# Half of the weight loads of a hybrid block kernel issued by ScalarE's DMA queue

## The chip, the cores and the metric

The kernel runs as one program on all 8 cores of a Trainium2 chip. The time of an execution is that of its slowest core, in microseconds of the device. Each core handles 64 of the 256 tokens (cores 2c and 2c+1 take chunk c) and one half of the 2048 output columns; no core speaks to another. The names used below: TensorE (PE) does the matmuls, VectorE (DVE) and ScalarE (ACT) the elementwise work, SyncE (SP) issues transfers. SP and ACT each have a DMA queue of their own; the transfers of both are carried by the core's 16 DMA engines.

## What is computed

One layer of a block with two parallel branches, in float32, batch 1, sequence 256, width 2048:

```
h = rmsnorm(x, norm_w)
u = h @ w_in                      # (2048, 14848)
aq, ak, av, az, rq, rk, rv, rz, ga, gr = split_cols(u)
o_a = window_attention(aq, ak, av, q_norm_w, k_norm_w, sinks)   # 32 heads, 4 kv heads, 128 keys
o_r = retention(rq, rk, rv, ret_gn_w)                           # 8 heads, decaying, group norm
y_a = (o_a * silu(az)) @ w_br_attn
y_r = (o_r * silu(rz)) @ w_br_ret
merged = sigmoid(ga) * y_a + sigmoid(gr) * y_r
out = x + merged @ w_out
```

The weights dominate: of the 166 MB that a core reads, all but some 2.4 MB are weights, and each byte of them is used once.

## The kernel before, in words

**Units.** The weights are cut into 156 units of 1 MiB, numbered u = 0 to 155 in the order in which TensorE uses them. A unit is 128 partitions by 2048 floats, contiguous in memory. `UNITS` lists them: 4 deep ones (the k and v columns), 12 wide ones, then eight times one deep unit and 8 wide ones, then wide units only. The last 8 (u = 148 to 155) come from `w_out`, all others from `stream`. A wide unit is 8 matmuls of 512 columns (16 of 256 for the retention's values and for w_out). A deep one is first split by ACT (`w_hi`, `split_hi`) and DVE (`w_lo`, `split_lo`) into a high and a low part, and then multiplied in three passes, from u = 16 on for two token tiles.

**The ring.** Units lie in `w_raw`, a ring of 8 slots (`RING`): unit u goes to slot u % 8. A slot is free again when unit u - 8 has been used: `wide_done` counts the wide units that PE has finished, `deep_lo` the halves of deep units that DVE has split. `raw_loaded[slot]` counts landings.

**SP's program** (lines 298 to 338) is: x in pieces, two small tables, and `load_unit(u)` for all u in order. `load_unit` (line 300) waits until the slot is free and, from u = 3 (`IN_FLIGHT`), until unit u - 3 has landed; so at most three units are under way. The last unit is issued in four parts, each with a semaphore of its own. After unit Q_T_AT = 22 comes the small `decay` load, at the end the two stores of the output.

**The other engines** run one loop over u each (PE line 857, ACT line 389, DVE line 549). At PE's step u stand the matmuls of unit u, and behind them, at fixed steps, small work: transposes, scores, products for the retention (`U_AT`, 16 of them, lines 940 to 942). ACT's loop has no unit of its own; it holds only tasks at some steps, and most wait for PE or DVE to have reached the same step: `split_hi` of the deep unit u + 2, exponentials at SCORES_AT = 23 to 26, copies of transposes, the gates (line 378), the copies of every second retention product (line 466). Where a step has no task, ACT goes on at once.

Of the kernel before, what the change touches and what calls it, by code (L numbers as in the profile page):

```python
# [71 lines left out]
UNITS = [("deep", n) for n in range(DEEP_UNITS)] + [("wide", n) for n in range(_FIRST_WIDE)]  # L72
# [4 lines left out]
OUT_UNITS = STEPS  # L77
RING = 8
IN_FLIGHT = 3
W_SLOTS = 2  # L80
UNIT_ELEMS = DEEP_KT * NB

# [40 lines left out]
def hybrid_block_kernel(nc, x, stream, w_out, vectors, tables, decay, out):  # L123
# [33 lines left out]
    LAST = len(UNITS) - 1  # L157
# [6 lines left out]
    with ExitStack() as ctx:  # L164
# [19 lines left out]
        w_raw, _ = sb("w_raw", [P, RING, UNIT_ELEMS], r_ring)  # L184
# [80 lines left out]
        raw_loaded = [sem(f"raw_loaded{s}") for s in range(RING)]  # L265
        wide_done, wide_free = sem("wide_done"), [sem("wide_free0"), sem("wide_free1")]
# [28 lines left out]

        block = ctx.enter_context(nc.Block())

        @block.sync
        def _(sp):
            def load_unit(u):  # L300

                if u >= RING:
                    kind, n = UNITS[u - RING]
                    if kind == "wide":
                        sp.wait_ge(wide_done, n + 1)
                    else:
                        sp.wait_ge(deep_lo, 2 * (n + 1))
                if u >= IN_FLIGHT:
                    landed = u - IN_FLIGHT
                    sp.wait_ge(raw_loaded[landed % RING], 16 * (landed // RING + 1))  # L310
                src = stream[u] if u < len(UNITS) - OUT_UNITS else w_out[u - (len(UNITS) - OUT_UNITS)]
                if u < LAST:
                    sp.dma_start(w_raw[:, u % RING, :], src).then_inc(raw_loaded[u % RING], 16)
                    return

                for k in range(OUT_KT):
                    part = slice(k * UNIT_ELEMS // OUT_KT, (k + 1) * UNIT_ELEMS // OUT_KT)
                    sp.dma_start(w_raw[:, u % RING, part], src[:, part]).then_inc(last_loaded[k], 16)
# [8 lines left out]
                load_unit(u)  # L327
            sp.dma_start(x_s[:, 0, :], x[0:P, :]).then_inc(x_loaded[2], 16)
            for u in range(DEEP_UNITS, len(UNITS)):
                load_unit(u)  # L330
                if u == Q_T_AT:
                    sp.dma_start(decay_s[OWN, :], decay).then_inc(decay_loaded, 16)

# [14 lines left out]
        def _(act):  # L348
# [38 lines left out]
                h_hi(n, hT_own, 1)  # L387
            sum_squares(1)
            for u in range(len(UNITS)):
                if u in SPLIT_AT:  # L390
                    split_hi(SPLIT_AT[u])
                if u == RSTD_AT:
# [678 lines left out]
```

## Time and profile before

| | |
|---|---|
| time, median of 3 runs (lowest to highest) | 503.66 us (502.16 to 505.54) |
| profiled execution: its own time | 503.78 us |
| its span on the slowest core (core 2) | 502.0 us |
| spans of the 8 cores | 496.5 to 502.0 us |
| busy on core 2: PE, DVE, ACT | 396.6, 97.0, 71.9 us |
| moved by the DMA engines of core 2 | 166.54 MB, mean 332 GB/s |
| chain that ended last | DMA 84%, PE 13%, the rest 3% |
| weight units: issue to landing, median | 9.2 us |

Busy time is the time in which an engine executes. The chain is followed back from the last instruction, at each step to what released it. A DMA share of 1.00 says that the 16 DMA engines had packets under way all the time; the GB/s say what they moved.

### The profile page before, as it was taken

The numbers are of one execution on the slowest core, as the hardware profiler recorded it, in microseconds if no ns is written. First come the engines' busy times: TensorE is split into PE (matmuls) and PEld (weight loads), VectorE is DVE, ScalarE is ACT, GpSimd is POOL, SyncE is SP. The second block draws the span as 40 slices with busy tenths as digits, with TensorE's granted clock in tenths as the row PEclk, the third lists the DMA queues.
The fourth block names the chain that finished last, engine by engine and source line by source line (L and its number), as shares of the span: only waits on it lengthen the run. The fifth ranks groups of instructions, "written<-read, shape, count | busy, mean of one in ns | idle before, by whom it ended". The sixth has DMA issues, their size and how long they took to land.

```text
span 502.0 us, 4632 instructions; the slowest of 8 cores (496.5 to 502.0 us)
## 1 busy us (share of the span) xinstructions
PE 396.6 (79%) x1952; PEld 182.6 (36%) x1952; DVE 97.0 (19%) x176; ACT 71.9 (14%) x116; POOL 1.4 (0%) x6
## 2 busy tenths in 40 slices
PE   3589778899968977696959999998876676756676
PEld 2353242554515342342515534333323343212143
DVE  1654413442013110101004401011010021210100
ACT  1641210452021210101013211000010000000000
POOL 0000000000000000000000000000000000000000
PEclk9989989899997999898998999999999999999998
DMA  8999999999999999999999999999999999999995
GB/s 199 336 345 338 340 346 338 329 332 337 349 339 349 341 321 345 336 343 337 347 345 322 337 336 348 344 345 347 324 338 339 341 345 341 349 333 334 337 338 181
DMA packets 24068, 166.54 MB, mean 332 GB/s; under 512 B 2864, under 2 KB 3248, under 8 KB 4080
## 3 DMA queue, kind: packets, MB, share of 16 engines
q1 hardware_dynamic: 23984, 166.25, 98.1%
q8 instruction: 15, 0.25, 0.2%
q14 instruction: 5, 0.04, 0.0%
q0 software_dynamic: 64, 0.00, 0.0%
HBM read 165.98 MB, written 0.26 MB: 331 GB/s over the span
## 4 chain that ended last, share of the span: by engine, by line
DMA 84%; PE 13%; DVE 1%; SPq 1%; issue 1%; ACT 0%
DMA w_raw<-stream 81%; PE wide_acc L822 6%; DMA w_raw<-w_out 4%; PE wide_acc L847 1%; PE deep_acc L774 1%; PE deep_acc L776 1%; PE deep_acc L775 1%; PE deep_acc L940 1%; PE mis L926 1%; PE deep_acc L941 1%; PE deep_acc L942 1%; DVE w_lo L486 0%; ACT w_hi L357 0%; PE mis L744 0%; SPq L310 0%
## 5 line engine op out<-in xcount | busy, mean ns | idle before, releaser
L822 PE MATMUL wide_acc<-w_raw,hT_own 128*64 128x512 f32 x704 | 164.0, 605 | 16.8 <-DMA w_raw<-stream 16.8
L822 PEld LDWEIGHTS wide_acc<-w_raw,hT_own 128*64 128x64 f32 x704 | 46.3, 137 | 113.8 <-issue 80.6
L774 PE MATMUL deep_acc<-w_hi,hT_hi 128*128 128x512 f32 x80 | 38.7, 484 | 28.5 <-DVE w_lo L486 28.5
L486 DVE TENSOR_TENSOR w_lo<-w_raw,w_hi 128x1024 fp32r<-128x1024 f32 x24 | 28.5, 1222 | 125.4 <-ACT w_hi L357 125.3
L822 PE MATMUL wide_acc<-w_raw,grT 128*64 128x512 f32 x128 | 31.0, 604 | 18.0 <-DMA w_raw<-stream 17.9
L817 PE MATMUL wide_acc<-w_raw,uT 128*64 128x256 f32 x256 | 31.2, 385 | 17.5 <-DMA w_raw<-stream 17.5
L776 PE MATMUL deep_acc<-w_hi,hT_lo 128*128 128x512 f32 x80 | 36.9, 461 | 0.0
L775 PE MATMUL deep_acc<-w_lo,hT_hi 128*128 128x512 f32 x80 | 36.8, 460 | 0.0
L822 PE MATMUL wide_acc<-w_raw,gaT 128*64 128x512 f32 x128 | 31.0, 605 | 6.6 <-DMA w_raw<-stream 6.6
L357 ACT ACTIVATE w_hi<-w_raw 128x1024 fp32r<-128x1024 f32 x24 | 24.2, 1048 | 69.6 <-DMA w_raw<-stream 65.4
L774 PEld LDWEIGHTS deep_acc<-w_hi,hT_hi 128*128 128x128 f32 x80 | 18.4, 230 | 41.4 <-DVE w_lo L486 19.8
L817 PEld LDWEIGHTS wide_acc<-w_raw,uT 128*64 128x64 f32 x256 | 17.4, 136 | 31.5 <-DMA w_raw<-stream 21.4
L822 PEld LDWEIGHTS wide_acc<-w_raw,grT 128*64 128x64 f32 x128 | 8.0, 136 | 39.2 <-DMA w_raw<-stream 24.9
L847 PE MATMUL wide_acc<-w_raw,mT 128*64 128x256 f32 x128 | 16.8, 415 | 5.6 <-DMA w_raw<-w_out 5.6
L776 PEld LDWEIGHTS deep_acc<-w_hi,hT_lo 128*128 128x128 f32 x80 | 18.4, 230 | 4.7
L775 PEld LDWEIGHTS deep_acc<-w_lo,hT_hi 128*128 128x128 f32 x80 | 18.6, 233 | 4.0
L680 DVE TENSOR_SCALAR uT<-deep_acc,vec 128x512 f32<-128x512 f32 x8 | 6.0, 751 | 69.5 <-PE deep_acc L942 69.5
L822 PEld LDWEIGHTS wide_acc<-w_raw,gaT 128*64 128x64 f32 x128 | 7.8, 136 | 25.8 <-DMA w_raw<-stream 15.2
L847 PEld LDWEIGHTS wide_acc<-w_raw,mT 128*64 128x64 f32 x128 | 10.2, 147 | 12.0 <-issue 4.6
L940 PE MATMUL deep_acc<-aT_hi,x_hi 128*128 128x512 f32 x32 | 14.3, 447 | 0.0
L466 ACT ACTIVATE uT<-deep_acc,vec 128x512 f32<-128x512 f32 x8 | 5.5, 688 | 59.0 <-PE deep_acc L942 59.0
L744 PE MATMUL mis<-tab,x_s 128*128 128x128 f32 x32 | 6.6, 357 | 8.3 <-DMA tab<-tables 6.1
(126 smaller groups left out, 198.4 us busy)
## 6 DMA issues: line engine op xcount, KB each, us to landing
w_raw<-stream SPq DMA_DIRECT2D x148, 1024.0 KB, 9.2
w_raw<-w_out SPq DMA_DIRECT2D x7, 1024.0 KB, 9.5
x_s<-x SPq DMA_DIRECT2D x2, 512.0 KB, 6.0
x_s<-x SPq DMA_DIRECT2D x1, 1024.0 KB, 12.1
w_raw<-w_out SPq DMA_DIRECT2D x4, 256.0 KB, 7.4
out<-out_s SPq DMA_DIRECT2D x2, 128.0 KB, 4.1
tab<-tables SPq DMA_DIRECT2D x1, 146.0 KB, 4.9
decay_s<-decay SPq DMA_DIRECT2D x1, 128.0 KB, 9.9
```

The source lines that it names most:

```text
L357: nc.scalar.activation(w_hi[:, s % W_SLOTS].rearrange("p k n -> p (k n)"), w_raw[:, u % RING, e * WIDE_KT * NB:(e + 1) * WIDE_KT * NB], AC ...
L466: nc.scalar.activation(uT[:, c, :], deep_acc[0][:, :], ACT.Copy, scale=vec[:, V_NORM + c:V_NORM + c + 1]).then_inc(uT_ready[0], 1)
L486: nc.vector.tensor_tensor(w_lo[:, s % W_SLOTS].rearrange("p k n -> p (k n)"), w_raw[:, u % RING, e * WIDE_KT * NB:(e + 1) * WIDE_KT * NB], ...
L680: nc.vector.tensor_scalar(uT[:, c, :], deep_acc[1][:, :], vec[:, V_NORM + c:V_NORM + c + 1], None, ALU.mult).then_inc(uT_ready[1], 1)
L744: return nc.tensor.transpose(dst, src, ident)
L774: nc.tensor.matmul(dst, hT_hi[:, kt, toks], hi, start=(kt == 0), stop=False)
L775: nc.tensor.matmul(dst, hT_hi[:, kt, toks], lo, start=False, stop=False)
L776: ins = nc.tensor.matmul(dst, hT_lo[:, kt, toks], hi, start=False, stop=(kt == KT - 1))
L817: ins = nc.tensor.matmul(acc[a * CHUNK:(a + 1) * CHUNK, cols], uT[:, kt, h * CHUNK:(h + 1) * CHUNK], w[:, k, a, cols], start=(first and i ...
L822: ins = nc.tensor.matmul(acc[a * CHUNK:(a + 1) * CHUNK, :], own_cols(pair, kt), w[:, k, a, :], start=first, stop=last)
L847: ins = nc.tensor.matmul(acc[a * CHUNK:(a + 1) * CHUNK, 0:OUT_NB], own_cols(W_OUT, kt), w[:, k, a, :], start=False, stop=(kt == KT - 1))
L940: nc.tensor.matmul(dst, x_hi[:, t, cols], aT_hi[:, t, :], start=(t == 0), stop=False)
```

## The change

Units with odd numbers from 9 to 151 (72 of them) are issued by ACT, and no longer by SP. ACT does it at the head of its step u, for unit u + 6 (`ACT_LEAD`), and waits there for the slot alone, not for any landing. SP issues the other 84 units with both waits as before: the slot, and the landing of unit u - 3, which for an even u is now a unit of ACT's queue.

```diff
+ACT_LEAD = 6
...
+        def by_act(u):
+            return u % 2 == 1 and RING <= u < LAST - 2
+
+        def wait_slot_free(engine, u):
+            if u >= RING:
+                kind, n = UNITS[u - RING]
+                if kind == "wide":
+                    engine.wait_ge(wide_done, n + 1)
+                else:
+                    engine.wait_ge(deep_lo, 2 * (n + 1))
...
             def load_unit(u):
-                if u >= RING:
-                    kind, n = UNITS[u - RING]
-                    ...
+                wait_slot_free(sp, u)
                 if u >= IN_FLIGHT:
                     landed = u - IN_FLIGHT
                     sp.wait_ge(raw_loaded[landed % RING], 16 * (landed // RING + 1))
...
             for u in range(DEEP_UNITS, len(UNITS)):
-                load_unit(u)
+                if not by_act(u):
+                    load_unit(u)
...
             for u in range(len(UNITS)):        # ScalarE's loop
+                ahead = u + ACT_LEAD
+                if by_act(ahead):
+                    wait_slot_free(act, ahead)
+                    act.dma_start(w_raw[:, ahead % RING, :], unit_source(ahead)).then_inc(raw_loaded[ahead % RING], 16)
```

ACT's program around steps 21 to 27 before (line 357 splits a deep unit, 374 takes a root, 416 copies the transposed queries, 423 are the exponentials):

```order
L374 ACTIVATE root_106<-q_ss_100 128x16 [waits var_ready]
L416 ACTIVATE qT_72<-mis0,vec_91 128x512 [waits qT_done]
L416 ACTIVATE qT_72<-mis1,vec_91 128x512
L357 ACTIVATE w_hi_50<-w_raw_49 128x1024 [waits deep_done,raw_loaded1]
L357 ACTIVATE w_hi_50<-w_raw_49 128x1024 [waits deep_done]
L423 ACT_TABLE_LOAD
L423 ACTIVATE scores_76,denom_104<-scores_76,neg_max_103 128x128 [waits max_ready]
```

and the same place now, up to step 25:

```order
L387 ACTIVATE root_106<-q_ss_100 128x16 [waits var_ready]
L406 DMA w_raw_49<-stream 128x2048 [waits wide_done]
L433 ACTIVATE qT_72<-mis0,vec_91 128x512 [waits qT_done]
L433 ACTIVATE qT_72<-mis1,vec_91 128x512
L406 DMA w_raw_49<-stream 128x2048 [waits wide_done]
L370 ACTIVATE w_hi_50<-w_raw_49 128x1024 [waits deep_done,raw_loaded1]
L370 ACTIVATE w_hi_50<-w_raw_49 128x1024 [waits deep_done]
L440 ACT_TABLE_LOAD
L440 ACTIVATE scores_76,denom_104<-scores_76,neg_max_103 128x128 [waits max_ready]
L440 ACTIVATE scores_76,denom_104<-scores_76,neg_max_103 128x128 x3
L440 ACTIVATE scores_76,denom_104<-scores_76,neg_max_103 128x128 [waits max_ready]
L406 DMA w_raw_49<-stream 128x2048 [waits wide_done]
```

The three DMA rows are units 27, 29 and 31. Unit 31 now stands behind the split of unit 25 and behind eight exponentials (the second group's last three, `x3`, lie just ahead of it and are not shown).

SP's last issues before (units 148 to 152 and the last one; `raw_loaded` is the landing of unit u - 3):

```order
L313 DMA w_raw_49<-w_out 128x2048 [waits raw_loaded1,wide_done]
L313 DMA w_raw_49<-w_out 128x2048 [waits raw_loaded2,wide_done]
L313 DMA w_raw_49<-w_out 128x2048 [waits raw_loaded3,wide_done]
L313 DMA w_raw_49<-w_out 128x2048 [waits raw_loaded4,wide_done]
L313 DMA w_raw_49<-w_out 128x2048 [waits raw_loaded5,wide_done]
...
L318 DMA w_raw_49<-w_out 128x512 [waits raw_loaded0,wide_done]
```

and now (units 148, 150, 152, 153, 154 and the last):

```order
L325 DMA w_raw_49<-w_out 128x2048 [waits raw_loaded1,wide_done]
L325 DMA w_raw_49<-w_out 128x2048 [waits raw_loaded3,wide_done]
L325 DMA w_raw_49<-w_out 128x2048 [waits raw_loaded5,wide_done]
L325 DMA w_raw_49<-w_out 128x2048 [waits raw_loaded6,wide_done]
L325 DMA w_raw_49<-w_out 128x2048 [waits raw_loaded7,wide_done]
L330 DMA w_raw_49<-w_out 128x512 [waits raw_loaded0,wide_done]
```

Units 149 and 151 have left SP's queue, and from unit 152 on all stand in it again, in order.

## Rows read from the trace of the kernel before

**Rows 1.** Cores: span, mean granted TensorE clock.

```profile
core 0: 499.9 us, clock 0.867
core 2: 502.0 us, clock 0.966
```

**Rows 2.** The page, core 2: the span in 40 slices, DMA share, GB/s.

```profile
DMA  8999999999999999999999999999999999999995
GB/s 199 336 345 338 340 346 338 329 332 337 349 339 349 341 321 345 336 343 337 347 345 322 337 336 348 344 345 347 324 338 339 341 345 341 349 333 334 337 338 181
```

**Rows 3.** Stretches of core 2: length, engines' busy time, PE clock, DMA share, GB/s.

```profile
20.00:450.00 430.00, 354.32 (x1721) 161.13 (x1719) 86.27 (x160) 64.80 (x107) 1.16 (x2) 0.96 1.00 340
450.00:490.00 40.00, 27.33 (x160) 11.30 (x160) 3.18 (x5) 1.19 (x2) 0.00 (x0) 1.00 1.00 336
490.00:502.00 12.00, 7.32 (x52) 4.10 (x48) 0.42 (x1) 0.00 (x0) 0.00 (x0) 0.86 0.50 171
```

**Rows 4.** The page, core 2: the chain that ended last, by engine.

```profile
DMA 84%; PE 13%; DVE 1%; SPq 1%; issue 1%; ACT 0%
```

**Rows 5.** Waits of SP's queue on core 2: total us, times, longest.

```profile
SPq L310 <- DMA w_raw<-stream: 387.1, 143, 3.8
SPq L313 <- PE wide_acc L822: 1.6, 6, 0.3
```

**Rows 6.** DMA queues (packets, MB, share) and issues (count, size, us to landing).

```profile
q1 hardware_dynamic: 23984, 166.25, 98.1%
w_raw<-stream SPq DMA_DIRECT2D x148, 1024.0 KB, 9.2
rstd_own<-rstd_x POOLq DMA_DIRECT2D x2, 0.2 KB, 5.9
```

**Rows 7.** Issues by tile, core 2: ns of one issue, min/median/max.

```profile
L313 SPq DMA_DIRECT2D w_raw<-stream x148: 327/328/442, 2.6 to 463.3; - x148
L318 SPq DMA_DIRECT2D w_raw<-w_out x4: 328/488/1370, 488.3 to 489.8; - x4
```

**Rows 8.** The start on core 2: ACT's timeline, then the chain: start, us, what.

```profile
30.90 1.04 ACT L357 ACTIVATE w_hi<-w_raw 128x1024 fp32r<-128x1024 f32 x1
32.43 1.06 ACT L357 ACTIVATE w_hi<-w_raw 128x1024 fp32r<-128x1024 f32 x1 [0.49 <-PE deep_acc L776]
38.51 0.21 ACT L374 ACTIVATE root<-k_ss 128x4 f32<-128x4 f32 x1 [5.03 <-DVE k_ss L518]
...
29.54 9.05 DMA w_raw<-stream
38.66 8.79 DMA w_raw<-stream
```

**Rows 9.** Steps 20 to 25 on core 2: ACT's timeline, then the chain.

```profile
85.42 0.21 ACT L374 ACTIVATE root<-q_ss 128x16 f32<-128x16 f32 x1 [17.52 <-DVE q_ss L518]
89.20 1.26 ACT L416 ACTIVATE qT<-mis,vec 128x512 f32<-128x512 f32 x2 [3.56 <-PE mis L744]
94.36 2.00 ACT L357 ACTIVATE w_hi<-w_raw 128x1024 fp32r<-128x1024 f32 x2 [3.89 <-DMA w_raw<-stream]
103.22 0.19 ACT L423 ACTIVATION_READ_ACCUMULATOR scores<-scores,neg_max 128x1 f32 x1
...
94.40 10.13 DMA w_raw<-stream
```

**Rows 10.** Core 0: SP's wait for a slot, one stretch, PE's timeline.

```profile
SPq L313 <- PE wide_acc L822: 1.0, 4, 0.3
...
300.00:350.00 50.00, 50.00 (x180) 20.22 (x182) 4.50 (x6) 4.81 (x7) 0.00 (x0) 0.81 1.00 344
...
373.39 4.43 PE L822 MATMUL wide_acc<-w_raw,gaT 128*64 128x512 f32 x16
379.55 4.43 PE L822 MATMUL wide_acc<-w_raw,gaT 128*64 128x512 f32 x16
```

**Rows 11.** The end of the chain on core 2: start, us, what.

```profile
482.38 9.88 DMA w_raw<-w_out
...
492.31 7.11 PE wide_acc L847 x48
499.44 0.42 DVE out_s L738
```

More of the change, by code:

```diff
@@ L296, in hybrid_block_kernel, with unit_source @@
         block = ctx.enter_context(nc.Block())
+        def by_act(u):
[7 more added lines that the diff above has]
+                    engine.wait_ge(deep_lo, 2 * (n + 1))
+        def unit_source(u):
+            return stream[u] if u < len(UNITS) - OUT_UNITS else w_out[u - (len(UNITS) - OUT_UNITS)]
         @block.sync
@@ L300, in load_unit @@
             def load_unit(u):
-                if u >= RING:
-                    kind, n = UNITS[u - RING]
[L304 to L307, printed above, removed]
+                wait_slot_free(sp, u)
                 if u >= IN_FLIGHT:
@@ L310, in load_unit @@
                     sp.wait_ge(raw_loaded[landed % RING], 16 * (landed // RING + 1))
-                src = stream[u] if u < len(UNITS) - OUT_UNITS else w_out[u - (len(UNITS) - OUT_UNITS)]
+                src = unit_source(u)
                 if u < LAST:
```

## The prediction

> **What bounds the kernel now.** I read the spans of the cores first: 499.9 us on a core with a TensorE clock of 0.867 and 502.0 us on one with 0.966 [rows 1]. A slower TensorE does not make a longer core, so TensorE is not the bound. The 40 slices come next: from the second slice to the last but one every DMA digit is 9, at 321 to 349 GB/s [rows 2]. The stretches say the same with two more digits: between 20 and 450 us the share is 1.00 at 340 GB/s, while PE is busy for 354 of 430 us [rows 3]. The chain confirms it: 84% of it is DMA [rows 4]. SP's own waits tell which rule paces the queue. It stood 387 us in line 310, the wait for the landing of unit u - 3, and 1.6 us in all for a slot that PE had not emptied [rows 5]. A unit takes 9.2 us from issue to landing [rows 6] with three under way, so one lands every 9.2 / 3 = 3.07 us, and 1.0486 MB in 3.07 us are 342 GB/s, the rate of the stretch. So line 310 is where SP stands, but it is not what costs: with the DMA engines at a share of 1.00, a unit that is issued earlier joins a queue that is full already.
>
> Two questions follow. Does the second queue change the rate at which 16 busy engines move bytes? And does any issue come so late that they run dry?
>
> **Issue cost.** SP is rid of 72 issues at 0.328 us each [rows 7], 23.6 us of a queue that waits 387 us [rows 5]: worth 0. ACT takes the same 23.6 us. It is busy for 64.8 of 430 us [rows 3], so they fit; where a task of ACT stands behind an issue it comes about 0.33 us later, and PE, which has 430 - 354 = 76 us of slack in that stretch, absorbs it. This is 0 as long as the DMA engines have work; without that cover it would be at most 72 x 0.33 = 24 us. An issue can also take longer, 1.37 us for the worst of the four pieces at the end [rows 7]: at that price on all 72 ACT would give 99 us, and still fit.
>
> **The start.** Unit 9 is ACT's first, at its step 3, behind the split of unit 3, which ends at 33.5 us [rows 8]. Before, it went out when unit 6 landed: unit 4 landed at 29.5 and unit 7 at 38.6 [rows 8], so unit 6 at about 35.6. Unit 11 goes out behind the root that ends at 38.7 [rows 8], before at the landing of unit 8, about 41.6. Both are 2 to 3 us earlier, into full engines: 0.
>
> **The middle, where ACT is late.** This is the new wait: whatever ACT waits for now stands ahead of its next load. The widest place that I found is between steps 23 and 25. Unit 29 can go out at 90.5 (behind qT), unit 31 only after the exponentials that end at 103.4 [rows 9]: 12.9 us without an issue from ACT. Under way at 94.4, when unit 25 has landed, are units 26, 27, 28 and 29, four units or 4 x 3.07 = 12.3 us of work, up to 106.7, and SP adds unit 30 as soon as 27 lands. Before, unit 31 went out at the landing of 28, at 94.40 + 10.13 = 104.5 [rows 9]; now at 103.4. Even here nothing comes later: 0.
>
> The tightest place for slots is a core with a slow TensorE. On core 0 PE is busy for 50.0 of 50 us at a clock of 0.81 between 300 and 350 us, and SP had to wait 4 times, 0.3 us at most, for a slot [rows 10]: five units lie in the ring, three are under way. When PE ends unit c, before, SP sends c + 8 at once. ACT sends it at step c + 2, so a task at step c + 1 holds it until PE has ended c + 1 and its extra work. Two units and one block of products take 379.55 - 373.39 = 6.16 us there [rows 10], one unit 4.43 / 2 = 2.2 us, so the delay is 2.2 + 1.7 = 3.9 us, against two other units under way, 6.1 us of work. Again covered: 0. If it were not covered, this is the ACT rival below.
>
> **Rate with two queues.** The trace of before has one queue with weights, so this price is not in it. From below: the best slices of this kernel move 349 GB/s, from above the worst 321 [rows 2], at the same DMA share. On the 470 us from 20 to 490 us these are -470 x (1 - 340/349) = -12 us and +470 x (340/321 - 1) = +28 us. I take 340, change 0, since share 1.00 stands beside every one of these rates: what varies them is not how much is queued. The nearest row is the 430 us mean itself. The Trainium skill, "DMA: Bandwidth & Descriptors", section "Rules for kernel authors", says that spreading DMAs over issuing engines does not help bandwidth, since all run on the same 16 engines and interleave; by it the term is 0, by the best slices it would be -12, and no run so far shows two queues here. The same page, section "Queues, rings and completion order", lets each DMA engine go round the queues that have work, packet by packet; that would give each queue half the rate while both hold units.
>
> **Landing.** The slot limit lets ACT have up to four units under way (c + 1 to c + 7) and SP about two, as unit e needs e - 3 landed. Six units at one per 3.07 us mean some 18 us from issue to landing, where it was 9.2 [rows 6]. It costs nothing in itself. Neighbours land in pairs, so PE waits for an even unit while the odd one lies there, and then does two in a row; that moves PE's waits and not their end. Small transfers, as rstd_own with 5.9 us [rows 6], get slower by a few us; that one is needed only when the first queries are scaled.
>
> **The end.** Units 152 to 155 are SP's alone, in order. Before, the chain ended with unit 153 at 492.26, then 7.11 us of PE for three units, 2.37 us each [rows 11]. If the last units land evenly PE has only the last to do behind the last byte: -2.4 us. If ACT's lead leaves SP's units bunched, one more unit is to be done: +2.4 us. I take 0.
>
> **Sum.** 0 + 0 + 0 + 0 + 0 on the execution's own 503.78 us; the median of the runs is 503.66, 0.1 us from it. **Forecast: 503.5 us**, no measurable change; its own range is 499 to 508 us (the end's 2.4 us on both sides and about half a per cent of rate). I count 1% (5 us) as what a measurement of this kernel can tell from no change.
>
> **Rivals.**
>
> *A better rate (faster), 0.16.* A unit of before is complete only when the slowest of 16 DMA engines has done its part, and three units are a short queue for the fastest. With six the fast ones might never pause. For it: rates of 349 GB/s occur [rows 2]. Against: the share of 1.00 [rows 3]. It gives 503.7 - 12 = 491.6 us at most. The Trainium skill, same page, section "SWDGE vs HWDGE vs iDMA", reports about 702 GB/s for two cores that share a memory stack and both stream 1 MiB loads, 351 for each, from one queue; by that the stretch would shrink by 15 us, and the trace's 340 is 3% below it.
>
> *A worse rate (slower), 0.13.* Two streams alternate at the DMA engines, and the memory sees more places at once. For it: rates of 321 to 324 GB/s exist at share 1.00 [rows 2]. Against: they come in three single slices, and before them all 8 cores stream at once anyway. At a mean of 330, half way down, it gives 503.7 + 470 x (340/330 - 1) = 518 us, at most 531.
>
> *ACT issues late (slower), 0.09.* On the cores with the slow clock, in the 16 steps with retention products, ACT's copy waits for PE one step further than a free slot needs. It decides once the delay of 3.9 us passes the 6.1 us that are under way, as when two such tasks follow each other or DVE is late too. Eight copies on ACT with 1.3 us of dry DMA engines each make 10 us: 514 us. For it: the ring is at its brim there [rows 10].
>
> *It does not do what it says, 0.04.* ACT reaches its issues no earlier than SP did, and three units stay under way: 503.7 us.
>
> **The numbers.** The forecast has 0.58 and with the last rival 0.62 for within 1%; faster 0.16; slower 0.13 + 0.09 = 0.22. A range from 494 to 513 us holds the 0.62, about half of the faster rival (its milder rates) and about half of each slower one, some 0.8.
>
> **What would show it.** GB/s between 20 and 450 us within 337 to 343 and a share of 1.00: the rate term. Two issuers in the list of issues, 72 and 84 units, landing at 12 to 24 us: that more is under way. SP's total wait still above 300 us. A share below 1.00 between 90 and 110 or 300 and 400 us would show late issues, and a rate off 340 at share 1.00 one of the rate rivals. The prediction is wrong if the mean rate leaves 337 to 343.

## The result and the profile after

The changed kernel takes 507.45 us (median of 6 runs, 506.59 to 509.87); the kernel before, timed beside it, 504.0 us (502.16 to 505.54). The ratio is 1.0084 with a 95% interval of 1.0062 to 1.0105 (the two medians by themselves give 1.0068): **0.8% slower**, within the 1% that the forecast counted as no change, but clear of the noise. The forecast, 503.5 us, said that nothing measurable would happen, and that is not so. Some executions of any kernel run in a slower state; all ratios and medians from here on leave them out.

The profiled execution took 506.59 us. Its cores, two of eight; the spans of all run from 499.6 to 504.8 us, where before they ran from 496.5 to 502.0 (means 502.3 and 499.1):

```profile
core 0: 504.8 us, clock 0.905
core 2: 499.6 us, clock 0.949
```

The whole chip is some 3 us later, not one core. The 40 slices of core 0, the slowest, answer to [rows 2]:

```profile
DMA  8999999999999999999999999999999999999985
GB/s 263 341 346 339 348 343 328 324 336 343 340 349 343 332 328 343 332 343 351 342 325 336 343 343 328 347 347 310 334 336 346 340 345 339 321 336 336 339 275 154
```

From the second slice on the digits are 9 as before, up to the last slice but one (480 to 492 us): 8 and 275 GB/s, where [rows 2] have 9 and 338. The stretches (columns as in [rows 3]) say the same:

```profile
20.00:450.00 430.00, 361.06 (x1702) 166.84 (x1704) 84.92 (x158) 61.31 (x104) 1.17 (x2) 0.91 1.00 338
450.00:490.00 40.00, 31.26 (x138) 12.02 (x136) 2.77 (x4) 1.19 (x2) 0.00 (x0) 0.79 0.95 323
490.00:506.00 16.00, 11.93 (x90) 6.65 (x86) 0.85 (x2) 0.00 (x0) 0.00 (x0) 0.80 0.55 160
```

Between 450 and 490 us the DMA share is 0.95 and the rate 323 GB/s, before 1.00 and 336 [rows 3]; 40 us x 13 GB/s are 0.5 MB, half a weight unit. Cut finer:

```profile
484.00:486.00 2.00, 2.00 (x16) 1.46 (x14) 0.00 (x0) 0.00 (x0) 0.00 (x0) 0.66 0.70 217
486.00:488.00 2.00, 1.57 (x12) 0.75 (x8) 0.00 (x0) 0.39 (x1) 0.00 (x0) 0.81 0.45 98
488.00:490.00 2.00, 1.74 (x14) 1.15 (x16) 0.00 (x0) 0.20 (x1) 0.00 (x0) 0.81 1.01 360
```

So there is a hole: for 4 us, with three units still to come and one under way, the DMA engines of this core stand at a share of 0.70 and 0.45. The chain of waits at the end (start, us, what) shows what follows it, and answers to [rows 11]:

```profile
467.74 13.27 DMA w_raw<-w_out
481.14 5.75 PE wide_acc L864 x32
...
488.26 4.43 PE wide_acc L864 x32
...
493.37 8.59 PE wide_acc L864 x64
...
501.98 0.43 DVE out_s L755
```

Behind the last load of the chain, landed at 481.01, PE has almost without a gap all that is left: 128 matmuls, eight units at 16 each. Before, the chain went over a load that landed at 492.26, and PE had 48 matmuls behind it. This chain alone would say that PE's backlog ends the kernel, but the last quarter of unit 155 lands only at 500.2 us, 1.8 us before PE's end; how late loads and late matmuls share the loss is reckoned below.

**How the hole comes about.** The issues and landings of single units on core 0, read from the trace unit by unit (us, before and after):

| unit | before: issued, landed | after: issued, landed | after, by |
|---|---|---|---|
| 148 | 466.7, 476.1 | 467.7, 481.0 | SP |
| 149 | 469.7, 478.6 | 460.9, 480.0 | ACT |
| 150 | 472.6, 481.6 | 473.3, 486.1 | SP |
| 151 | 476.2, 484.9 | 466.5, 485.9 | ACT |
| 152 | 478.7, 487.3 | 480.1, 488.4 | SP |
| 153 | 481.7, 490.5 | 486.1, 491.6 | SP |
| 154 | 485.0, 493.5 | 486.5, 496.6 | SP |
| 155, in four parts | 487.4, 496.1 | 488.5, 500.2 | SP |

Before, units land one by one, 20.0 / 7 = 2.9 us apart on the mean. Now 148 and 149 land 1 us apart, 150 and 151 0.2 us apart, and 5 us lie between the pairs. SP's rule is still "unit u only when u - 3 has landed": 153 waits for 150, 154 for 151. In the body of the kernel ACT has up to four units of its own under way beside them. Here it has none left. Until 150 and 151 have landed at 486, only 152 is under way beside them, and most DMA engines have already done their parts of all three: the share is 0.59 and 0.20 in the two half microseconds before 486.0. SP issues 153 at 486.1 and 154 at 486.5, and the packets come in number only from 487.0 on (0.04 and 0.08 in the two half microseconds between). SP had no wait for a slot to speak of here, and the bytes that the DMA engines do not move in this time are missing at the end.

The waits and issues of SP (total us, times, longest) answer to [rows 5] and [rows 6]:

```profile
SPq L322 <- DMA w_raw<-stream: 418.6, 72, 7.7
SPq L322 <- DMA w_raw<-w_out: 13.6, 3, 6.4
SPq L325 <- PE wide_acc L839: 0.9, 4, 0.3
w_raw<-stream SPq DMA_DIRECT2D x78, 1024.0 KB, 12.8
w_raw<-stream ACTq DMA_DIRECT2D x70, 1024.0 KB, 17.9
q1 hardware_dynamic: 13616, 90.75, 53.5%
q10 hardware_dynamic: 10368, 75.50, 43.9%
```

The work is shared and more is under way, as forecast; the line to look at is the second, three waits for landings of the last stage, 4.5 us each on the mean, the longest 6.4. The waits of the first line are as long (418.6 / 72 = 5.8 us each) but ACT's units are under way meanwhile, and the share from 20 to 450 us is 1.00. In line 310 SP never waited over 3.8 us before [rows 5].

**How much of the loss is where.** I added up the bytes that each core had moved by a fixed time, mean of the eight cores. At 450 us the changed kernel has 151.08 MB and the kernel before 151.51: 0.43 MB, or 1.3 us at 340 GB/s, are lost in the long body already, where the rates by core are 338 to 340 GB/s instead of 339 to 341. At 490 us it is 164.13 against 164.95, 2.4 us. The last unit lands 2.9 us later (498.32 against 495.46), and the spans are 3.2 us longer. So of 3.2 us some 1.3 come from the body and 1.9 from the last 50 us.

The same 3.2 us can be cut in another way, which tells late bytes from late matmuls: on the mean of the cores PE's last matmul ends 1.3 us behind the last landing, and before it was 1.1. So 2.9 us are a last landing that comes late, and only 0.3 us are matmuls that PE still has to do. (Core 5 has the longest such rest, 2.4 us against 0.8.)

### The profile page after: what moved, and what is told of

The parts are those of the page before. It is cut to its first block, busy times and chain, and to the rows that moved or that the text cites. A ratio compares the mean times of both kernels' runs of the same rounds, so it can differ in the third digit from the quotient of the medians.

```text
span 504.8 us, 4560 instructions; the slowest of 8 cores (499.6 to 504.8 us)
## 1 busy us (share of the span) xinstructions
PE 413.2 (82%) x1952; PEld 192.4 (38%) x1952; DVE 97.1 (19%) x176; ACT 72.0 (14%) x116; POOL 1.4 (0%) x6
## 4 chain that ended last, share of the span: by engine, by line
DMA 67%; PE 25%; DVE 4%; ACT 2%; issue 1%; SPq 0%; DVEq 0%
DMA w_raw<-stream 64%; PE wide_acc L839 9%; PE wide_acc L864 4%; PE deep_acc L791 3%; PE deep_acc L792 3%; PE deep_acc L793 3%; DMA w_raw<-w_out 3%; DVE w_lo L503 2%; ACT w_hi L370 1%; PE wide_acc L834 1%; PE mis L904 1%; PE mis L761 1%; PE deep_acc L957 1%; ACT squares L382 0%; PE deep_acc L958 0%
## 5 line engine op out<-in xcount | busy, mean ns | idle before, releaser
L839 PE MATMUL wide_acc<-w_raw,hT_own 128*64 128x512 f32 x704 | 167.1, 615 | 26.7 <-DMA w_raw<-stream 26.7
L839 PEld LDWEIGHTS wide_acc<-w_raw,hT_own 128*64 128x64 f32 x704 | 47.7, 140 | 125.8 <-issue 91.8
L791 PE MATMUL deep_acc<-w_hi,hT_hi 128*128 128x512 f32 x80 | 37.4, 467 | 23.3 <-DVE w_lo L503 23.0
L834 PE MATMUL wide_acc<-w_raw,uT 128*64 128x256 f32 x256 | 38.1, 464 | 10.5 <-DMA w_raw<-stream 10.5
L839 PE MATMUL wide_acc<-w_raw,grT 128*64 128x512 f32 x128 | 38.1, 749 | 10.4 <-DMA w_raw<-stream 10.4
L793 PE MATMUL deep_acc<-w_hi,hT_lo 128*128 128x512 f32 x80 | 35.3, 441 | 0.0
L834 PEld LDWEIGHTS wide_acc<-w_raw,uT 128*64 128x64 f32 x256 | 22.2, 165 | 26.6 <-DMA w_raw<-stream 11.3
L839 PEld LDWEIGHTS wide_acc<-w_raw,grT 128*64 128x64 f32 x128 | 10.9, 164 | 35.5 <-issue 26.8
L864 PE MATMUL wide_acc<-w_raw,mT 128*64 128x256 f32 x128 | 18.8, 463 | 2.9 <-DMA w_raw<-w_out 2.2
L959 PE MATMUL deep_acc<-aT_hi,x_lo 128*128 128x512 f32 x32 | 12.7, 398 | 0.0
## 6 DMA issues: line engine op xcount, KB each, us to landing
w_raw<-stream SPq DMA_DIRECT2D x78, 1024.0 KB, 12.8
w_raw<-stream ACTq DMA_DIRECT2D x70, 1024.0 KB, 17.9
x_s<-x SPq DMA_DIRECT2D x1, 1024.0 KB, 12.8
```

Of the source, the lines that this page charges most:

```text
L791: nc.tensor.matmul(dst, hT_hi[:, kt, toks], hi, start=(kt == 0), stop=False)
L793: ins = nc.tensor.matmul(dst, hT_lo[:, kt, toks], hi, start=False, stop=(kt == KT - 1))
L834: ins = nc.tensor.matmul(acc[a * CHUNK:(a + 1) * CHUNK, cols], uT[:, kt, h * CHUNK:(h + 1) * CHUNK], w[:, k, a, cols], start=(first and i ...
L839: ins = nc.tensor.matmul(acc[a * CHUNK:(a + 1) * CHUNK, :], own_cols(pair, kt), w[:, k, a, :], start=first, stop=last)
L864: ins = nc.tensor.matmul(acc[a * CHUNK:(a + 1) * CHUNK, 0:OUT_NB], own_cols(W_OUT, kt), w[:, k, a, :], start=False, stop=(kt == KT - 1))
L959: ins = nc.tensor.matmul(dst, x_lo[:, t, cols], aT_hi[:, t, :], start=False, stop=(t == TILES - 1))
```

## The experiments

Ratios are to the kernel before on the same chip, with 95% intervals. The changed kernel itself was run twice more: 0.6% slower on one chip, 1.3% on another. So a version is compared with the changed kernel of its own chip where there is one.

| group (kernel before, us) | kernel | ratio | interval | us |
|---|---|---|---|---|
| 1 (511.94) | SP alone from unit 136 | 1.0057 | 1.0031 to 1.0083 | 514.75 |
| | last three without landing rule | 1.0052 | 1.0025 to 1.0079 | 514.68 |
| | ACT only from unit 120 | 1.0068 | 1.0042 to 1.0094 | 515.34 |
| | one queue, six under way | 1.0010 | 0.9988 to 1.0033 | 512.16 |
| 2 (501.69) | the changed kernel | 1.0129 | 1.0115 to 1.0144 | 508.21 |
| | two queues, no landing rule | 1.0082 | 1.0058 to 1.0107 | 506.04 |
| | ACT too waits for landings | 1.0256 | 1.0211 to 1.0301 | 514.29 |
| 3 (503.71) | no landing rule, then SP alone | 1.0055 | 1.0035 to 1.0075 | 506.89 |
| | SP alone from 136, again | 1.0063 | 1.0048 to 1.0078 | 507.09 |
| | one queue, six, then three | 1.0017 | 1.0000 to 1.0034 | 504.34 |
| 4 (512.12) | the changed kernel | 1.0057 | 1.0034 to 1.0080 | 514.93 |
| | last three free, again | 1.0041 | 1.0018 to 1.0065 | 514.15 |
| | loads only, one queue, three | 0.9809 | 0.9768 to 0.9850 | 502.0 |
| | loads only, two queues, three each | 0.9853 | 0.9815 to 0.9891 | 504.65 |
| 5 (504.81) | loads only, one queue, six | 0.9820 | 0.9795 to 0.9844 | 496.07 |
| | loads only, two queues, three in all | 0.9952 | 0.9930 to 0.9974 | 502.75 |

Three theories stood against each other. **A**: SP's landing rule, once it looks across two queues, holds units back while the DMA engines run dry. **B**: two queues, or six units under way, as such cost rate or order. **C**: units arrive in bursts, and TensorE's clock falls in them.

### Group 1: where the loss sits

The hand-over to SP alone at unit 136, long before the end:

```
-            return u % 2 == 1 and RING <= u < LAST - 2
+            return u % 2 == 1 and RING <= u < 136
```

> ACT issues the odd units 9 to 135 only; SP issues all from 136 on, as before the change. Theory A (landing rule at the end: SP may send 153 only when 150 has landed, which now lands together with 151, so that only unit 152 is under way for 2 us and the last four land 3 us late): that loss goes, DMA share between 480 and 490 us back at 0.97 or more, time 504 to 505 us, 0 to 1 us above before. Theory B (two queues cost rate in the whole stretch, 338 against 340 GB/s): 126 of 147 units are still loaded by two queues in turn, so most of the 3.5 us stays, 506.5 us or more. Theory C (units that land in pairs make PE work in bursts and lower its clock at the end): the pairs are gone for the last 20 units, so the clock after 470 us goes back to 1.00 and this one alone cannot tell C from A.

No landing rule for the last three units:

```
-                if u >= IN_FLIGHT:
+                if IN_FLIGHT <= u < LAST - 2:
```

> The changed kernel, but SP's last three units (153, 154, 155) wait for their slot alone and for no landing. Theory A: they are sent about 6 us earlier, DMA share between 484 and 488 us goes from 0.45 to 0.70 up to about 1, the last unit lands 3 us earlier, time 504 to 505 us. Theory B: 507 us, as the rate is lost before. Theory C: units still land in pairs, PE still has four units to do at the low clock at the end, 8.6 us, so the time stays at 506.5 us or more although the last unit lands earlier.

ACT's queue in the last quarter alone:

```
-            return u % 2 == 1 and RING <= u < LAST - 2
+            return u % 2 == 1 and 120 <= u < LAST - 2
```

> ACT issues the odd units 121 to 151 only; SP issues all others. Theory A: the end is that of the changed kernel, so nearly all of the loss is there, 507 us. Theory B: two queues for 31 of 147 units only, a fifth of the loss, 504.7 us. Theory C: 507 us, with a clock below 0.9 after 450 us.

The kernel before with more under way in its one queue:

```
-IN_FLIGHT = 3
+IN_FLIGHT = 6
```

> The kernel before with IN_FLIGHT = 6: one queue, six units under way, landing in order. If more transfers under way cost rate in themselves (theory B, by depth), GB/s between 20 and 450 us falls to 338 or less and the time is 505 to 506 us. If B is due to the two queues in turn, 340 GB/s and 503 to 504.5 us. The rival of the prediction, a better rate by a longer queue, would give 345 GB/s or more and under 499 us. Theory A: no starving at the end, as the landing rule reaches six units back; landing takes 18 us.

Measured: 1.0057, 1.0052, 1.0068, 1.0010. The last says that six under way in one queue change nothing in the time. The third loses no less although ACT's queue works in the last quarter only, so most of the loss doesn't need the long body. The first two took away the place where I had seen the hole, and the loss stayed. A first reading would be that theory A is dead; the rows of the repeated run below say why it is not.

### Group 2: the rule, and the changed kernel beside it

> The changed kernel again, on the chip of this call, as the measure for the others (the first four variants ran on a chip where the kernel before takes 512 us). If the loss is a property of the kernel, the ratio to before is again 1.006 to 1.011. The sum of theories A and B: the variant that gave the end back to SP lost 0.57% and the one with ACT in the end only lost 0.68%; if both parts are separate and add, this one loses 1.0 to 1.3%; if they are one cause in two guises, it loses about as much as either, 0.6 to 0.8%.

> The kernel before, profiled on the chip of this call, for its rate between 20 and 450 us and its end. Theory B wants the rate 0.4% or more above that of the two-queue kernels of this call, theory A equal rates and a DMA share near 1 up to 490 us.

No landing rule at all, so that each queue waits for its slot only:

```
-                if u >= IN_FLIGHT:
+                if IN_FLIGHT <= u < RING:
```

> The changed kernel, but from unit 8 on SP waits for no landing at all, only for its slot. Both queues hold up to four units, the even one no longer paced by the odd one. Theory A: the end is no longer starved, as with the last three free; and if the coupling of even units to landings of odd ones is what makes them land in pairs, PE's work in bursts goes too: 0 to 0.3% above before. Theory B (two queues taking turns cost rate): 0.5% above before as the others. Theory C: as long as neighbours land together the clock at the end stays near 0.8 and four units are left for PE behind the end, 0.5% or more.

The rule for ACT as well:

```
+                    act.wait_ge(raw_loaded[(ahead - IN_FLIGHT) % RING], 16 * ((ahead - IN_FLIGHT) // RING + 1))
```

> The changed kernel, but ACT too waits for the landing of unit u - 3 before it sends unit u, so at most three units are under way on the two queues together and they land in order, 9 us after issue. It separates two queues as such from what they hold. Theory B by the queues taking turns: 0.4 to 0.6% above before, 338 GB/s against 340. Theories A and C (landing in pairs, with a starved end and bursts on PE): no pairs, no loss, 0 to 0.2% above before, unless ACT's tasks now make issues late, which would show as a DMA share below 0.99 in the middle and cost more than 1%.

On this chip the changed kernel loses 1.29%, and without the rule 0.82%; the intervals don't meet. The profiled execution of the kernel before took 502.99 us. The stretch from 480 to 490 us on cores 2 and 4, first of the kernel before:

```profile
480.00:490.00 10.00, 7.25 (x63) 4.12 (x61) 0.42 (x1) 0.00 (x0) 0.00 (x0) 1.00 1.00 343
480.00:490.00 10.00, 7.12 (x58) 4.00 (x56) 0.43 (x1) 0.60 (x1) 0.00 (x0) 1.00 0.99 345
```

of the changed kernel, same cores, the two with the deepest hole:

```profile
480.00:490.00 10.00, 8.99 (x66) 5.94 (x66) 1.30 (x2) 0.60 (x1) 0.00 (x0) 0.81 0.74 252
480.00:490.00 10.00, 8.24 (x72) 5.92 (x72) 0.27 (x1) 0.60 (x1) 0.00 (x0) 1.00 0.82 251
```

and of the kernel without the rule, core 5:

```profile
480.00:490.00 10.00, 7.22 (x47) 4.18 (x48) 0.85 (x2) 0.60 (x1) 0.00 (x0) 0.77 0.99 343
```

On these two cores the hole is 90 GB/s x 10 us = 0.9 MB deep, almost one unit. On the mean of the eight it is half of that: 289 GB/s against 335 of the kernel before. Without the rule it is gone, at 330 GB/s on the mean and a share of 0.98 to 1.00 on every core. In bytes, mean of the eight cores, the three have moved 151.72, 151.22 and 151.64 MB at 450 us, and 165.20, 164.15 and 165.26 MB at 490. So it is SP's rule that costs bytes, 1.5 us of them in the body and another 1.6 us up to 490: with the rule gone, both are back. **This part of A is shown.**

But the kernel without the rule has its bytes in time, and is still 0.82% slower. Its chain on core 7 ends so:

```profile
465.34 23.09 DMA w_raw<-w_out
...
488.57 1.95 PE wide_acc L864 x16
490.52 0.58 PE wide_acc L851 x4
491.10 7.28 PE wide_acc L864 x64
498.38 0.02 issue
498.40 0.42 DVE out_s L755
```

and that of the kernel before on the same chip and core:

```profile
484.38 8.72 DMA w_raw<-w_out
493.10 0.04 issue
493.14 3.70 PE wide_acc L847 x32
496.85 0.02 issue
496.87 0.42 DVE out_s L738
```

The last landing that PE waits for comes 4.7 us earlier (488.43 against 493.10), but with five units of PE work behind it instead of two: 1.95 + 0.58 + 7.28 = 9.8 us against 3.7. Half of the cores end like this one, with 9.6 to 16.8 us of PE behind the last landing that it waited for; in the kernel before no core had over 3.7. It looks as if PE's backlog were the loss, but that is not so: the last part of unit 155 lands at 497.2 us on this core, where it was 495.7, and both times PE is done 1.1 us later. The loads from 492 to 496 us, first without the rule, then before:

```profile
492.00:494.00 2.00, 2.00 (x22) 1.35 (x20) 0.00 (x0) 0.00 (x0) 0.00 (x0) 1.00 0.43 162
494.00:496.00 2.00, 2.00 (x20) 1.09 (x18) 0.00 (x0) 0.00 (x0) 0.00 (x0) 1.00 0.08 32
```

```profile
492.00:494.00 2.00, 0.85 (x8) 0.62 (x10) 0.00 (x0) 0.00 (x0) 0.00 (x0) 1.00 0.93 338
494.00:496.00 2.00, 2.00 (x22) 1.29 (x18) 0.00 (x0) 0.00 (x0) 0.00 (x0) 1.00 0.25 91
```

The loads thin out earlier and the last of them lands later. A share of 0.08 is little more than one of 16 DMA engines: the others are done. A unit has landed when its semaphore has gone up 16 times, and the trace has the time of each step. In the kernel before, first and last step of a unit lie 2.4 us apart (median between 50 and 450 us), in the changed kernel 3.0, without the rule 5.0, and 6.7 for the units that land after 470 us. So the more is under way, the further the 16 parts of a unit drift apart, and the last unit has to wait for its latest part. In the 10 us before its last landing a core moves 2.97 MB on the mean in the kernel before, 2.75 in the changed kernel and 2.30 without the rule: 0.67 MB less, or 2.0 us. It does not take two queues. The kernel with one queue and six under way has its steps 7 us apart, 10 at the end, and moves 1.61 MB in those 10 us; its core 7, whose last part lands at 506.8:

```profile
500.00:510.00 10.00, 6.97 (x62) 3.87 (x58) 0.42 (x1) 0.00 (x0) 0.00 (x0) 1.00 0.14 51
```

That accounts for most of what is left without the rule. Of the 2.3 us by which the spans are longer on the mean (500.6 against 498.3), 1.7 are the last landing, at the same bytes at 490 us, and 0.6 are matmuls behind it (PE's end 1.6 us behind the last landing instead of 1.0). Some 0.4 of these 0.6 come from core 5, the slowest, with 3.9 us behind its last landing and a PE clock of 0.58 from 484 to 492 us; the other seven stand at 1.1 to 1.5 us. The changed kernel on this chip, with spans 4.7 us longer, divides into 4.1 and 0.6. Leaving the rule out thus takes one loss away and brings in another: the hole goes, and the end drains more slowly. That the slow drain alone makes the 1.7 us is reckoned from the traces, not isolated by a run of two queues. The Trainium skill, "DMA: Bandwidth & Descriptors", section "Queues, rings and completion order", lets each DMA engine go round its queues packet by packet; the pairs in the table of units, landing 0.2 and 1 us apart though issued 7 us apart, agree.

The kernel in which ACT waits for landings as well is 2.6% slower. Its rate on core 7:

```profile
20.00:450.00 430.00, 366.60 (x1674) 170.25 (x1675) 85.44 (x159) 64.59 (x107) 1.16 (x2) 0.88 0.99 329
```

329 GB/s, 331 on the mean of the cores; 470 x (340/331 - 1) = 13 us, and 2.56% of 501.69 are 12.8. The expectation names ACT's late issues as the cause, and the share of 0.98 or 0.99 on every core is its sign. But the same rule across two queues loses 1.4% without any compute, as the kernels of loads alone show below, so how much of the 2.6% is due to ACT's tasks stays open.

### Group 3: does the hand-over itself starve?

> The kernel before once more, as the profile that the other three of this call are laid beside: 340 GB/s between 20 and 450 us, DMA share near 1 and TensorE clock 1.00 from 450 to 490 us, two or three units left for PE behind the landing of the last but two.

SP's rule left out where ACT helps, SP alone with its rule from 136:

```
-            return u % 2 == 1 and RING <= u < LAST - 2
+            return u % 2 == 1 and RING <= u < 136
-                if u >= IN_FLIGHT:
+                if IN_FLIGHT <= u < RING or u >= 136:
```

> Two queues without SP's landing rule for units 8 to 135, then SP alone with its rule from 136 on, as before the change. So far: leaving the rule out of the changed kernel brought its loss from 1.29% to 0.82% and the rate of the stretch back to that of before. If what is left is the end (units landing out of order and in bunches, so that PE has four left), this one is within 0.2% of before. If two queues cost something of their own in the stretch, it stays 0.5% or more above before, with a rate below that of the kernel before in this call.

> The variant with SP alone from unit 136 on, but with SP's landing rule before that, beside the one without it, on one chip. It lost 0.57% where its end was like that of before. If that loss is the landing rule in the stretch (SP's even unit waits for an odd one of the slow queue, and the DMA engines run thin for moments), it is again 0.4 to 0.7%, and the one without the rule gains it back; the rate between 20 and 450 us is then 0.3% or more below before. If it was the chip, both variants are equal, and at before.

One queue, six under way up to unit 135, then three:

```
+                under_way = IN_FLIGHT if u < RING or u >= 136 else 6
-                    landed = u - IN_FLIGHT
+                    landed = u - under_way
```

> One queue, SP's, with six units under way from unit 8 to 135 and three from 136 on. On one queue six under way all the time were 0.1% slower than before, not to be told from it, while more bytes had moved by 450 us than in the variants with three under way. If a longer queue gives rate in the stretch and only costs at the end, this one is faster than before by 0.1 to 0.3%. If depth does nothing, it is within 0.1%.

Measured: 1.0055, 1.0063, 1.0017. The first was to be within 0.2% if only the end were at fault, and the last faster than before if depth gave rate; neither came true. The five microseconds in which the hand-over at unit 136 falls, of the kernel before (core 0), of the one with SP alone from 136 (core 6), and of the one whose rule was left out before 136 (core 5):

```profile
435.00:440.00 5.00, 2.73 (x12) 0.88 (x14) 0.00 (x0) 0.00 (x0) 0.00 (x0) 1.00 1.02 344
```

```profile
435.00:440.00 5.00, 3.52 (x20) 1.28 (x18) 0.69 (x1) 0.00 (x0) 0.00 (x0) 1.00 0.71 229
450.00:490.00 40.00, 26.75 (x148) 10.33 (x148) 2.77 (x4) 1.19 (x2) 0.00 (x0) 1.00 1.00 340
```

```profile
430.00:435.00 5.00, 3.04 (x16) 0.83 (x12) 2.60 (x12) 0.20 (x1) 0.00 (x0) 1.00 0.63 233
435.00:440.00 5.00, 4.66 (x24) 1.48 (x20) 0.69 (x1) 0.00 (x0) 0.00 (x0) 1.00 0.79 249
```

This is what the first group lacked. The hole did not go, it moved: where the number of units under way falls from six to three, SP's next issue waits for a landing that comes late, and the DMA engines run dry. On the mean of the cores the kernel before moves 6.74 MB between 430 and 450 us, and these two 6.03 and 5.91. At the end (450 to 490 us) the one with SP alone from 136 has a share of 1.00, 340 GB/s and PE's clock at 1.00, as before, and it is still 0.6% slower, 3.4 us. At 490 us it is 0.86 MB behind the kernel before (163.75 against 164.61), 2.5 us; the kernel whose rule was left out up to 136 is 0.59 MB behind (164.02), 1.7 us of the 3.2 that it loses. So bytes that go missing at unit 136 are not made up later, and PE's clock at the end is not needed for the loss. The rest of the 3.2 us, in the kernel whose rule was left out, is a wider spread of the cores: its spans are 1.8 us longer than before on the mean, and the time is that of the slowest core.

The kernel with one queue meets the same step down, on this core deeper still (core 7; 6.08 MB between 430 and 450 us on the mean of the cores):

```profile
430.00:435.00 5.00, 5.00 (x24) 1.83 (x22) 2.71 (x11) 0.20 (x1) 0.00 (x0) 0.66 0.29 121
```

and loses next to nothing. At 400 us it had moved 134.68 MB on the mean of the cores, the kernel before 134.15, the two with two queues 133.97 and 134.29; at 490 us it has 164.49, behind the 164.61 of the kernel before. More under way in one queue is a loan: half a megabyte ahead, given back when the depth falls. The two-queue kernels pay the step down without having had that advance.

### Groups 4 and 5: loads alone

> The changed kernel as the measure on this chip: 0.8 to 1.3% above before.

> The changed kernel with units 153, 154 and 155 freed of SP's landing rule. If starving at the end is the larger part of the loss, it goes from about 1.0% to 0.5% or less, and the DMA engines keep their share of 0.9 or more between 480 and 490 us. If pairs and PE's lower clock are the larger part, it stays within 0.2% of the changed kernel, although the bytes arrive earlier.

The last three units without a landing rule are at 1.0041, the changed kernel beside it at 1.0057; the intervals overlap, so on this chip the edit is inconclusive. The profiled executions say why it can't give much: the last landing comes 1.3 us earlier (506.5 against 507.8 on the mean), but PE's end is now 2.0 us behind it instead of 1.3. When bytes come sooner, the units that land together do leave PE a backlog that eats a part of the gain.

The next four kernels hold the stream of weights and nothing else: no compute, and so no wait for a slot. Their loops are one function, called by SP, or by SP and ACT for every second unit (`QUEUES`), with the landing rule `UNDER_WAY` units back in the same queue, and in the last kernel three units back across both.

> No compute: the 156 units are loaded into the ring by SP with three under way, then 256 KB of the ring are stored as output (x, tables, vectors and decay are not loaded). It measures the stream alone: 163.6 MB at 340 GB/s are 481 us; with start and store 486 to 490 us.

> The same loads, even units by SP and odd ones by ACT, each queue with three under way (each waits for the landing of its own third last), no compute. If two queues taking turns cost rate, it takes 2 us or more longer than the one-queue stream. If the loss in the changed kernel comes from its waits and its end alone, both take the same within 1 us.

> No compute: the loads alone on SP's queue, six under way. If units under way let the 16 DMA engines drift apart, so that the last unit waits for the engine that is behind, this is as late as two queues with three each, 0.985 of before, and the last unit lands over 5 us after 490 us although most bytes are there. If it is the second queue, this one is as one queue with three under way, 0.981 of before.

> No compute: the loads alone, even units by SP and odd ones by ACT, each after the landing of the unit three before it, so three under way in all. By drift: 0.981 of before, as one queue with three. By two queues: 0.985 of before. If units that share the DMA engines land together and leave only one under way, the DMA engines run thin here all the time, and it is slower than both, over 0.99 of before.

The first of the four was to take 486 to 490 us and took 502, as this chip moves 333 GB/s and not 340; ratios are to the kernel before on the same chip, 512.12 us. One queue with three under way against two with three each: 0.9809 and 0.9853, intervals that overlap. By cores the second is 2 us longer (spans of 500.7 against 498.8 us on the mean) with nearly the same bytes at 490 us (162.3 against 162.1 MB). That is the slow drain again, with no PE in it: 1.90 MB instead of 2.77 in the 10 us before the last landing, and 8 us instead of 2.7 between the parts of a unit at the end. The kernel with one queue and six was to tell depth from the second queue, 0.985 against 0.981. It came out at 0.9820, whose interval holds both, but in its trace the drain is as slow (1.47 MB, parts 9 us apart), so the slow drain goes with depth; in one queue its cost does not show in the time. One queue with six against two with three in all, on the other chip: 0.9820 and 0.9952, clearly apart, 1.3%. These two differ in depth as well as in queues; against one queue with three, 0.9809 on its own chip, it is 1.4%. The share and the rate from 20 to 450 us on a core of each:

```profile
20.00:450.00 430.00, 0.00 (x0) 1.00 1.00 341
```

```profile
20.00:450.00 430.00, 0.00 (x0) 1.00 1.00 332
```

The first is of core 1 of one queue with six (340 to 342 on all cores), the second of core 5 of two queues with three in all (332 to 339). A landing rule across two queues costs here too, with no compute beside it. But it does not do it by a hole: the share is 1.00 on both. The rate falls while the engines count as busy, most of all on cores 4 and 5. That part of the loss has no explanation in these runs.

## Why the prediction was wrong, point by point

- **Issue cost, taken 0**: held. SP waits longer than before (418.6 us), and with ACT's queue in the last quarter alone, 16 issues of ACT instead of 72, the loss is no smaller.
- **The start, taken 0**: held; the second slice moves 341 GB/s, and before 336.
- **The middle where ACT is late, taken 0**: held, and its rival did not come in. The shares from 20 to 450 us are 1.00 on all cores, and SP stood 1.6 us in all for slots on core 0, as little as before on core 2.
- **Rate with two queues, taken 0**: missed by a little. 338.7 GB/s on the mean, before 339.8, is inside the 337 to 343 that I had named, but those 0.3% are 1.3 us. Two queues without the landing rule move 340 on all eight cores, so it is not the second queue that costs, but the rule across it. Neither rate rival came in.
- **Landing**: the sizes held (12.8 us for SP's units, 17.9 for ACT's, 12 to 24 forecast), and so did the pairs. What was built on them, "It costs nothing in itself" and "that moves PE's waits and not their end", is wrong: the pairs make the landings late that SP's rule waits for, and PE's end comes 0.3 to 0.6 us further behind the last landing.
- **The end, taken 0 between -2.4 and +2.4**: **this is the step that failed.** It measured +1.9 us in the profiled execution. On the chip of group 2, where spans were 4.7 us longer on the mean (503.0 against 498.3) and 1.5 of them came from the body, it was +3.2, outside its bounds. The term was added up from PE's work behind a last landing that stays where it was. PE's part is small: 0.3 us, on the other chip 0.6. What moved is the last landing, by 2.9 us and 4.1 us with the body's share in it, because SP's last issues wait for landings of units that now come in pairs, with nothing of ACT's under way to cover it. So +1.9 lies within the bounds of 2.4, but for another reason than they were made for. That landings pair and that SP's rule stays stood in two different paragraphs; I had checked the cover of the rule in the middle, where ACT's four units give it, and not at the end, where they run out.
- **Sum**: with 1.3 and 1.9 in place of two of the zeros it is 503.78 + 3.2 = 507.0 us.

Of what was to be looked for, nearly all lay between 20 and 450 us and came true; more than half of the loss lies behind it.

**Theory C** stays a suspicion. PE's clock was 1.00 on every core from 484 to 492 us before; in the changed kernel it is 0.77 to 0.81 there on four of eight cores (0, 1, 4 and 5). A block of 64 of the last stage's matmuls takes 7.1 to 7.3 us at 1.00 and 8.59 at 0.81, so 1.3 to 1.5 us on such a core if nothing else held PE; three of the four are the longest of the execution (504.4 to 504.8 us), the fourth is among the shortest (499.9). It was not isolated: no run kept the bunches and took away the fall. But it has a ceiling: PE's end is 1.3 to 2.4 us behind the last landing on these four cores and 0.7 to 1.1 on the others, and on the mean of the eight PE's end is only 0.3 us further behind the last landing than before, whatever the clock. The kernel with SP alone from 136 loses 0.6% with the clock at 1.00 on all cores from 484 to 492 us, so a loss of this size does not need it. The one without the rule has 1.00 on seven of eight, but its slowest core is the eighth, at 0.58.

**Open**: why the loss of the changed kernel is 0.6% on one chip and 0.8 to 1.3% on others; why the rate falls at a share of 1.00 when the landing rule goes across queues; why one queue with more under way gets half a megabyte ahead, which can pay for its slow drain, and two queues do not (134.8 MB at 400 us without the rule, 134.7 before, on the chip of group 2). And nothing that was tried beats the kernel before; the best, one queue with six under way, is at 1.001.

## What to carry to other kernels

A pacing rule of the form "issue u when u - n has landed" is made for one queue in order; when units are dealt to two queues, their order of landing changes, and the rule must be walked through again, above all where one queue runs out of work and its cover goes. Where the DMA engines are busy all the time, look at each change of depth and at the end of the stream, and count the bytes moved by a fixed time. At the end, compare when the last part lands and how long the compute goes on behind it; a chain of waits can name the compute where the last bytes were as late. With more under way the parts of a unit drift apart, so a deep queue drains more slowly; three under way in one queue did best there.

## What the runs showed of the hardware

- Two queues with half the units each move the same 340 GB/s as one queue does, with 20 us from issue to landing instead of 9.2. The Trainium skill, "DMA: Bandwidth & Descriptors", section "Rules for kernel authors", says that spreading transfers over issuing engines does not help bandwidth; the runs agree: 340 against 340 GB/s with compute and no landing rule, 334 against 333 with loads alone.
- Transfers of 1 MB issued 7 us apart in two queues landed 0.2 to 1 us apart; in one queue they land 3.1 us apart, in order.
- The 16 parts of a 1 MB transfer land 2.4 us apart with three transfers under way in one queue, 5.0 us with two queues and 20 us from issue to landing, and 7.3 us with six in one queue. In the last 10 us before the last landing these move 2.97, 2.30 and 1.61 MB.
- When the DMA engines had run nearly dry, packets came in number some 1 us after the next issue (issued at 486.1, share 0.04 and 0.08 up to 487.0).
- More units under way in one queue put it 0.5 MB ahead at 400 us, and the advance was gone at 490.
- The granted clock of TensorE was 1.00 on all cores from 484 to 492 us when units came one by one, and 0.77 to 0.81 on half of them when they came in bunches; that the bunches are the cause was not shown. 0.81 is neither of the two levels (1.2 and 2.4 GHz) but lies between them.
